# Layer 0's first normalisation: one rooted copy of x on VectorE, two modulated copies on ScalarE, and the spread of the roots placed before a matmul group

**Profiler page.** How to read it: one execution, slowest core, us unless ns; L and a number is a source line. 1 busy time by engine, 2 the same in 40 slices (tenths; PEclk the granted TensorE clock), 3 DMA queues, 4 the chain that set the end, 5 groups by cost and what they waited for, 6 DMA issues and landing times.

```text
span 1189.5 us, 19794 instructions
## 1 busy us (share of the span) xinstructions
PE 1154.9 (97%) x7892; PEld 1090.9 (92%) x7892; DVE 610.7 (51%) x1387; ACT 448.8 (38%) x1015; POOL 364.0 (31%) x284
## 2 busy tenths in 40 slices
PE   3989999999999999999999999999999999999997
PEld 2789989989999999999999999998999999999997
DVE  4747766765664533252485354676344452324246
ACT  4433455444453111142354354544445311114233
POOL 1023331154352121223352233124434212222343
PEclk9999999999999999999999999999999999999999
DMA  8613132333310112224451111222211011222235
GB/s 344 221 55 113 67 106 71 106 103 101 119 59 19 36 53 89 91 92 160 139 193 53 62 47 38 79 98 68 65 57 52 28 44 36 89 93 80 101 115 179
DMA packets 41994, 110.56 MB, mean 93 GB/s; under 512 B 5936, under 2 KB 20400, under 8 KB 40624
## 3 DMA queue, kind: packets, MB, share of 16 engines
q1 hardware_dynamic: 37872, 105.38, 25.9%
q10 hardware_dynamic: 4032, 3.93, 0.9%
HBM read 99.08 MB, written 10.22 MB: 92 GB/s over the span
## 4 chain that ended last, share of the span: by engine, by line
PE 90%; DVE 1%; issue 0%; DVEq 0%; ACT 0%; ACTq 0%
PE psum L1145 72%; PE psum L1155 5%; PE psum L1174 5%; PE psum L1163 5%; PE psum L1182 1%; PE psum L1191 1%; PE psum L1200 0%; PE psum L1292 0%; DVE xy L1462 0%; PE psum L186 0%; DVE prob L1621 0%; PE psum L1208 0%; DVE xy L1747 0%; PE psum L1283 0%; PE psum L1284 0%
## 5 line engine op out<-in xcount | busy, mean ns | idle before, releaser
L291 POOL TENSOR_TENSOR w_lo<-w_raw,w_hi 128x512 fp32r<-128x512 f32 x144 | 203.1, 1430 | 643.6 <-ACT w_hi L285 639.1
L1145 PE MATMUL psum<-h_hi,w_hi 128*128 128x384 f32 x1680 | 350.7, 343 | 0.5 <-ACT w_hi L285 0.5
L1145 PE MATMUL psum<-h_lo,w_hi 128*128 128x384 f32 x1680 | 350.0, 340 | 0.0
L1145 PE MATMUL psum<-h_hi,w_lo 128*128 128x384 f32 x1680 | 326.8, 335 | 0.0
L1145 PEld LDWEIGHTS psum<-h_hi,w_hi 128*128 128x128 f32 x1680 | 286.7, 188 | 13.6 <-issue 9.4
L1145 PEld LDWEIGHTS psum<-h_hi,w_lo 128*128 128x128 f32 x1680 | 294.7, 188 | 0.0
L1145 PEld LDWEIGHTS psum<-h_lo,w_hi 128*128 128x128 f32 x1680 | 290.1, 188 | 4.1 <-issue 4.0
L285 ACT CAST w_hi<-w_raw 128x512 fp32r<-128x512 f32 x144 | 82.0, 618 | 163.0 <-PE psum L1145 144.1
L1029 ACT ACTIVATE prob<-prob,stat 128x512 f32<-128x512 f32 (+2 forms) x144 | 96.4, 671 | 84.8 <-DVE stat L1621 84.6
L1631 DVE TENSOR_SCALAR prob<-prob,stat 128x512 f32<-128x512 f32 (+1 forms) x144 | 83.5, 580 | 6.5
L1036 ACT COPY prob<-psum 128x512 f32<-128x512 f32 (+1 forms) x144 | 75.1, 544 | 27.2 <-PE psum L1163 26.7
(11 more groups left out here) (122 smaller groups left out, 1067.8 us busy)
## 6 DMA issues: line engine op xcount, KB each, us to landing
w_raw<-in_w_tiles SPq DMA_DIRECT2D x72, 512.0 KB, 3.3
xy<-in_w_mod SPq DMA_DIRECT2D x32, 512.0 KB, 4.2
table<-in_rpb SPq DMA_DIRECT2D x48, 192.0 KB, 3.4
slots<-in_w_mod SPq DMA_DIRECT2D x8, 1024.0 KB, 6.4
table<-in_w_tiles SPq DMA_DIRECT2D x16, 512.0 KB, 3.5
xy<-in_xT SPq DMA_DIRECT2D x8, 576.0 KB, 8.0
slots<-in_xT SPq DMA_DIRECT2D x8, 384.0 KB, 4.8
x_kept<-xy SPq DMA_DIRECT2D x8, 384.0 KB, 5.2
```

The lines of the kernel that those rows point to most:

```text
L291: nc.gpsimd.tensor_tensor(w_lo[:, w % 2, a:b], RAW[raw_at(w)][:, a:b], w_hi[:, w % 2, a:b], ALU.subtract).then_inc(s.lo_ready, 1)
L1145: return nc.tensor.matmul(psum[:, bank, 0:CH], a[:, w % 2, k, :], h[:, k, cols], start=(turn == 0 and k == order[0]), stop=(turn == 2 and ...
```

**Starting point.**

| what | value |
|---|---|
| time, median of 3 runs | 1189.86 us (1188.18 to 1191.13) |
| the profiled execution: its time, its span | 1191.58 us, 1189.5 us |
| PE, DVE, ACT, POOL busy | 97%, 51%, 38%, 31% of the span |
| chain that ended last, by engine | PE 90%, DVE 1% |
| the eight tiles of layer 0's first projection on PE | from 35.08 us to 74.28 us |
| granted TensorE clock, 45 to 50 us / 70 to 72 us | 1.00 / 0.50 |

**Task.**

```python
def rmsnorm(x, g):
    xf = x.astype(jnp.float32)
    y = xf * lax.rsqrt(jnp.mean(xf * xf, axis=-1, keepdims=True) + EPS)
    return (y * g.astype(jnp.float32)).astype(x.dtype)

def modulate(x, cond, g, w_mod, b_mod):
    mod = jax.nn.silu(cond) @ w_mod + b_mod
    shift, scale, gate = jnp.split(mod[:, None, :], 3, axis=-1)
    return rmsnorm(x, g) * (1 + scale) + shift, gate

def project(x, cond, g, w_mod, b_mod, w_in):
    h, gate = modulate(x, cond, g, w_mod, b_mod)
    return split_proj(h @ w_in), gate
```

**Modification.** Tile 0 is made as before, chunk by chunk. For the tiles 1 to 7 VectorE multiplies x by the roots in place (`root`); ScalarE reads that product twice, with scale and shift of the tile, and writes the high half of h and the whole h, each in two instructions of 1024 and 128 columns (`make_whole`); VectorE subtracts the first from the second over all 1152 columns in one instruction (`subtract_high`). `root(k + 1)` stands before `subtract_high(k)`, and the signal of the remainder comes once for a tile. On TensorE the spread of the roots comes before `make_rows(2)` and not after it; ScalarE's calls ahead of `copy_rstd(0)`, which are `copy_row(0)`, `high_half`, `copy_row(1)`, `copy_row(2)`, keep their order.

```diff
--- before.py
+++ after.py
@@ -516,16 +516,11 @@
         first_rstd = slots[:, 6]
         first_scaled = (slots[:, 9], slots[:, 10])
         AHEAD = 3
-        HALVES = ([(slice(0, 2 * CH), 0)], pieces(NCH - 1))
         ROW_BANK, TURN_BANK, SUM_BANK = 6, 7, 0
 
-        def first_parts(k):
-
-            return [pieces(c) for c in range(NCH)] if k == 0 else HALVES
-
-        def first_count(k, i):
-
-            return sum(len(first_parts(j)) for j in range(k)) + i + 1
+        def first_count(k, i=NCH - 1):
+
+            return i + 1 if k == 0 else NCH + k
 
         def sync_start(sp):
             sp.dma_start(cond_sb, cond).then_inc(consts_in, 16)
@@ -558,11 +553,24 @@
                     act.wait_ge(modT_ready, k - AHEAD + 1)
                 nc.scalar.copy(modrow[:, k % AHEAD], psum[:, ROW_BANK, 0:2 * P]).then_inc(modrow_ready, 1)
 
-            def make_high(k, i):
-                act.wait_ge(signals[0].scaled, first_count(k, i))
-                for cols, cnd in first_parts(k)[i]:
-                    last = nc.scalar.activation(h_hi[:, k, cols], first_scaled[k % 2][:, cols], ACT.Identity,
-                                                bias=mods[:, 0, k, cnd:cnd + 1])
+            def make_high(i):
+                act.wait_ge(signals[0].scaled, first_count(0, i))
+                for cols, cnd in pieces(i):
+                    last = nc.scalar.activation(h_hi[:, 0, cols], first_scaled[0][:, cols], ACT.Identity,
+                                                bias=mods[:, 0, 0, cnd:cnd + 1])
+                last.then_inc(signals[0].h_hi_ready, 1)
+
+            def make_whole(k):
+
+                act.wait_ge(signals[0].scaled, first_count(k))
+                for cols, cnd in ((LAT, 0), (CTX, 1)):
+                    nc.scalar.activation(h_hi[:, k, cols], xy[:, k, cols], ACT.Identity,
+                                         bias=mods[:, 0, k, cnd:cnd + 1], scale=mods[:, 0, KT + k, cnd:cnd + 1])
+                if k >= 2:
+                    act.wait_ge(signals[0].h_lo_ready, first_count(k - 2))
+                for cols, cnd in ((LAT, 0), (CTX, 1)):
+                    last = nc.scalar.activation(first_scaled[k % 2][:, cols], xy[:, k, cols], ACT.Identity,
+                                                bias=mods[:, 0, k, cnd:cnd + 1], scale=mods[:, 0, KT + k, cnd:cnd + 1])
                 last.then_inc(signals[0].h_hi_ready, 1)
 
             act.wait_ge(consts_in, 16 * CONSTS)
@@ -584,11 +592,13 @@
 
             copy_rstd(0)
             copy_rstd(1)
+            make_high(0)
+            copy_rstd(2)
+            make_high(1)
+            make_high(2)
             for k in range(KT):
-                for i in range(len(first_parts(k))):
-                    make_high(k, i)
-                    if k == 0 and i == 0:
-                        copy_rstd(2)
+                if k > 0:
+                    make_whole(k)
                 if k + AHEAD < KT:
                     copy_row(k + AHEAD)
                 if k == KT - 2:
@@ -632,8 +642,8 @@
 
                 if c == 0 and k % 4 == 0:
                     pe.wait_ge(s.lo_ready, k // 4 + 1)
-                if k == 0 or c != 1:
-                    pe.wait_ge(s.h_lo_ready, first_count(k, c if k == 0 else c // 2))
+                if k == 0 or c == 0:
+                    pe.wait_ge(s.h_lo_ready, first_count(k, c))
                 for n in range(2):
                     if k == 0 and n == 1:
                         pe.wait_ge(pro_copied, c + 1)
@@ -655,8 +665,8 @@
                     nc.tensor.matmul(psum[:, SUM_BANK, t:t + 1], squares[:, t * P:(t + 1) * P], ones[:, 0:1],
                                      start=True, stop=True).then_inc(pro_sums, 1)
 
+            pe.wait_ge(pro_ones, 1)
             pe.wait_ge(cond_ready, 1)
-            pe.wait_ge(pro_ones, 1)
             pe.wait_ge(consts_in, 16 * CONSTS)
             make_rows(0)
             sums(0)
@@ -665,9 +675,9 @@
             sums(2)
             make_rows(1)
             turn_row(1)
-            make_rows(2)
             for c in range(NCH):
                 spread(c)
+            make_rows(2)
             for k in range(KT):
                 project(k, 0)
                 if k + AHEAD < KT:
@@ -703,24 +713,32 @@
                                             ALU.add, ALU.mult))
                 settle()
 
-            def make_scaled(k, i):
-
-                if k >= 2:
-                    dve.wait_ge(s.h_lo_ready, first_count(k - 2, len(first_parts(k - 2)) - 1))
-                for cols, cnd in first_parts(k)[i]:
-                    last = nc.vector.scalar_tensor_tensor(first_scaled[k % 2][:, cols], xy[:, k, cols],
-                                                          mods[:, 0, KT + k, cnd:cnd + 1], first_rstd[:, cols],
+            def make_scaled(i):
+
+                for cols, cnd in pieces(i):
+                    last = nc.vector.scalar_tensor_tensor(first_scaled[0][:, cols], xy[:, 0, cols],
+                                                          mods[:, 0, KT, cnd:cnd + 1], first_rstd[:, cols],
                                                           ALU.mult, ALU.mult)
                 last.then_inc(s.scaled, 1)
 
-            def make_low(k, i):
-
-                dve.wait_ge(s.h_hi_ready, first_count(k, i))
-                for cols, cnd in first_parts(k)[i]:
-                    last = nc.vector.scalar_tensor_tensor(h_lo[:, k, cols], first_scaled[k % 2][:, cols],
-                                                          mods[:, 0, k, cnd:cnd + 1], h_hi[:, k, cols],
+            def make_low(i):
+
+                dve.wait_ge(s.h_hi_ready, first_count(0, i))
+                for cols, cnd in pieces(i):
+                    last = nc.vector.scalar_tensor_tensor(h_lo[:, 0, cols], first_scaled[0][:, cols],
+                                                          mods[:, 0, 0, cnd:cnd + 1], h_hi[:, 0, cols],
                                                           ALU.add, ALU.subtract)
                 last.then_inc(s.h_lo_ready, 1)
+
+            def root(k):
+
+                nc.vector.tensor_tensor(xy[:, k], xy[:, k], first_rstd, ALU.mult).then_inc(s.scaled, 1)
+
+            def subtract_high(k):
+
+                dve.wait_ge(s.h_hi_ready, first_count(k))
+                nc.vector.tensor_tensor(h_lo[:, k], first_scaled[k % 2], h_hi[:, k], ALU.subtract
+                                        ).then_inc(s.h_lo_ready, 1)
 
             own(nc.vector.memset(silu_c, 0.0))
             nc.vector.memset(ones[:, :], 1.0).then_inc(pro_ones, 1)
@@ -751,17 +769,19 @@
             own(nc.vector.tensor_scalar(ms, psum[:, SUM_BANK, 0:TT], 1.0 / D_MODEL, EPS, ALU.mult, ALU.add))
             settle()
             rsqrt(own, settle, rstd, ms, small[:, 2, 0:TT], small[:, 3, 0:TT], pro_norm[0])
-            for k in range(KT):
-                if k > 0:
-                    take_mods(k)
-                last = len(first_parts(k)) - 1
-                for i in range(last + 1):
-                    if k == 0:
-                        dve.wait_ge(pro_copied, i + 1)
-                    make_scaled(k, i)
-                    if i > 0:
-                        make_low(k, i - 1)
-                make_low(k, last)
+            for i in range(NCH):
+                dve.wait_ge(pro_copied, i + 1)
+                make_scaled(i)
+                if i > 0:
+                    make_low(i - 1)
+            take_mods(1)
+            root(1)
+            make_low(NCH - 1)
+            for k in range(1, KT):
+                if k + 1 < KT:
+                    take_mods(k + 1)
+                    root(k + 1)
+                subtract_high(k)
             settle()
 
         def sync_layer(sp, layer):
```

**After the run.** Change in run time: +1.6%.

The changed kernel took 1209.17 us (median of 6 runs, 1207.10 to 1214.23) against 1190.49 us before: the ratio is 1.0163, with a 95% interval of 1.0148 to 1.0177. It is slower by 18.7 us; 1200 had been forecast, with 1206 as the upper end. The profiled execution took 1207.1 us, with a span of 1205.3 us, 15.8 us above the span before; it is the fastest of the six, so the traces account for 15.8 of the 18.7 us.

A forecast was written before the change was run, and what follows sets the result against it. A ring through three engines was taken to set the pace: 10.3 us lost in the tiles, 1.7 at the start, 4.8 given back, net 7.2, 1197.1 us; about 3 for the clock gives 1200 us, range 1195.5 to 1206.

The forecast's parts named there:

- smaller waits: Waits of TensorE, place not named, expected to go beside those before tiles 6 and 7: some 0.6 us given back.
- lower clock: New gaps of over 2 us resemble the one before the clock fell earlier, so about 3 us were added.
- ScalarE's ring: Tiles 2 to 5 of the first projection: a ring through three engines takes 6.88 us, 2.2 us more than before.
- TensorE's waits at the end: Tiles 6 and 7: waits of 0.62 and 1.93 us and about 1.6 us at clock 0.50 go, 4.2 us.
- The start: Before tile 0: the third row's copy precedes the first root copy, which moves from 32.53 to about 34.25: 1.7 us lost.
- The strongest way to the other side: Projection: ScalarE's copies hide behind TensorE's 4.7 us, only the tail's 4.2 us count: 1185.6 us; faster by over 0.3% had 0.05.

**Why the prediction was wrong.**

The direction was right and the size was not: plus 10.1 us were forecast, plus 18.7 were measured. The two profiled executions differ by 15.8 us, which divide up as follows. A tile is one eighth of the features in layer 0's first projection; the times are from one tile's first matmul to the next.

| stretch on TensorE | before, us | after, us | measured | forecast |
|---|---|---|---|---|
| start of tile 0 | 35.11 | 35.95 | +0.8 | +1.7 |
| tile 0 to tile 1 | 5.81 | 7.60 | +1.8 | +1.5 |
| tile 1 to tile 5 | 18.93 | 30.52 | +11.6 | +8.8 |
| tile 5 to tile 6 | 4.28 | 6.86 | +2.6 | -0.6 |
| tile 6 to the end of the projection | 10.15 | 6.54 | -3.6 | -3.5 |
| all behind the projection | 1115.2 | 1117.8 | +2.6 | none |

Beside these the forecast took off 0.6 us for smaller waits and added 3 us for a lower clock.

**The main cause of the loss.** The new order ties the tiles of layer 0's first projection into two rings of the same length, paths that lead from the start of one tile to the start of the next: 7.24 us a tile where it was 4.70. In one, ScalarE's four wide activations stand behind its copy of a modulation row, which TensorE makes only after chunk 0 of the tile before. In the other, VectorE's subtraction stands behind the root of the next tile, and that behind a modulation whose row TensorE turns only after chunk 1 of the tile before. With the copy moved behind the activations alone the kernel took 1206.84 us, with the row turned early alone 1205.25, with both 1193.99, where the change as it is took 1209.17: some 15 us hang on the two rings together, and 3.9 us (the row turned early) or 2.3 (the later copy, not clear of the noise) on either alone.

**ScalarE's ring: right, a little short.** The forecast saw that the activations stay behind the row's copy and made the ring 6.88 us; it measures 7.24. The four activations were put at 2.75 us, worked out from three pieces that cover the 1152 columns in 1.63 us, and take 58.06 - 54.92 = 3.14, near twice the 1.63. Over the four tiles this is 1.4 of the 2.8 us by which tiles 1 to 5 exceed the forecast. The rest is in tile 2, at the lower clock and behind a later root. The subtraction was put at 1.36 us and takes 1.36.

**The step that failed: only one ring was followed.** The forecast said that tiles 6 and 7 have no row to wait for, so that TensorE's waits at the end would go. It walked ScalarE's program and not VectorE's, where the diff puts the root of tile k + 1 ahead of the subtraction of tile k. ScalarE was ready for tile 6 at 75.86 us, VectorE subtracted at 79.53, and tile 6 started 6.86 us after tile 5, where the forecast's sum leaves 4.28 - 0.62 = 3.66: 3.2 us, though TensorE at the lower clock level would have held tile 6 for part of that. With the row turned early alone, which opens VectorE's ring and leaves ScalarE's, tile 6 followed tile 5 after 3.24 us and the kernel took 1205.25 us in place of 1209.17. Before tile 2 the root came 0.6 us later than ScalarE. For the tiles between, the two rings tie, so that the second one cost nothing more, but would have kept the time had the first been opened.

**The clock: counted roughly.** 3 us were added for a lower clock. The profiled execution has two stretches at the lower clock level within the projection, at 44.8 to 48.1 and 75.4 to 78.8 us, one more than before. The first fell on the chain: tile 2 started 8.72 us after tile 1, 1.5 us more than the ring of 7.24, part of it the clock and part the later root. What the lower clock cost in all was not measured apart. The mean granted clock of the six runs goes from 0.994 at 1207.1 us to 0.989 at 1214.2 us: the slower a run, the lower its clock.

**The start: right in direction, its size not settled.** It was said that the spread's new place costs 1.7 us, because ScalarE copies the third row first. Tile 0 started 0.84 us later than before, and from 0.03 to 1.7 us later in the traces of the other kernels with the new place; the third row, now behind the spread, took 1.07 us where it had taken 1.94, so that the first roots were copied at 33.36 and not at the 34.25 that were forecast. With the spread put back alone, the wait ahead of tile 0 fell from 2.92 to 1.27 us, in one run.

**What no term covered: 2.6 us far behind the change.** The change takes 34 instructions out of VectorE's program, waits included. Some 1,070 us later one addition on VectorE comes 0.35 us later after its wait, loses its lead of 0.11 us over an operation of GpSimd, and TensorE waits 0.92 us for it. Behind that wait the granted clock fell to the lower level in three of the five traces that have it, which doubled the price: 1117.8 us behind the projection with the fall, 1116.5 without, 1115.2 before the change. With 34 writes that nothing reads put in place of these instructions the addition is on time again, the wait is gone, and 1114.9 to 1115.0 us lie behind the projection. The changed kernel then took 1206.67 us in place of 1209.17, the one with both rings opened 1191.97 in place of 1193.99; these medians by themselves are not clear of the noise.

**The strongest way to the other side** that was named, 1185.6 us if ScalarE's copies hide behind TensorE's work, didn't come even with both rings open. Tiles 3 to 5 then follow in 4.57 us, TensorE's own pace, and the end of the projection gains 3.4 us from tile 5 on; but tiles 1 and 2 follow the tile before them 1.8 and 1.5 us later than they did, so that the projection lasts 38.6 us where it lasted 39.2. The later start and the wait near the end outweigh these 0.6 us: that kernel took 1193.99 us.

**What to carry to other kernels.**

When work is handed from one engine to another in a loop, walk every engine's program from one iteration to the next, and write down what each instruction stands behind, not only what it needs: here neither the activations needed the row that was copied ahead of them, nor the subtraction the next tile's root. If two paths of a ring tie, an edit that opens one shows next to nothing and can be taken for a refutation, so look in its trace for the wait that has moved (5.27 us for ScalarE in one, 3.87 us for TensorE in the other) and open both. A busy total that falls, as VectorE's did by 4.2 us, says nothing about the order in which its results come.

**What the runs showed of the hardware that was not expected.**

The number of instructions ahead of an instruction in its engine's program can change its start by 0.35 us: VectorE was idle for 3.43 to 3.45 us before the same addition in the traces of the five kernels with the shorter VectorE program, and for 3.08 in the three with the old number of instructions. What in the place does it, the runs don't show; other numbers of writes were not tried.

When VectorE and GpSimd both read two operands from SBUF, the order of their starts decided who was held up: 0.11 us ahead, VectorE's addition took 0.55 us; 0.24 us behind, two such additions took 3.02 us and ended 0.4 us after GpSimd's 2.85. The Trainium skill, "SBUF — State Buffer", section "Who interferes with whom", says that an instruction of VectorE with two inputs in SBUF contends with one of GpSimd that reads SBUF, and that "Issue order, not op shape, decides who blocks"; this trace agrees.

Gaps of the same length before a tile were followed by different clocks: after 2.58 us of waiting before tile 1 and 2.40 us before tile 5 the granted clock fell (0.59 from 44 to 48 us, 0.57 from 75 to 79), after 2.32, 2.40 and 2.50 us before tiles 2 to 4 it stayed at 1.00. Near the end a wait of 0.92 us was followed by the lower level in three traces of five. TensorE's clock could not be forecast from the length of one gap here.
